# Full-width final products in the 64-wide gated recurrences

## The chip, the cores and the metric

The kernel runs on one NeuronCore of a Trainium2 chip. The metric is the time of one execution of the whole program on the device in microseconds (us). It is compared as the median of several runs.

## The reference, cut to what matters

The program computes two transformer blocks for 512 tokens and 256 context tokens at width 1024. The first has a recurrence with 4 heads of width 128 (`hgrn2`), the second block has two layers, each with a gated linear recurrence with 4 heads of width 64 in both directions. For each head the reference runs, chunk by chunk:

```python
new_state = (jnp.exp(b_last[:, :, 0, :])[..., None] * state
             + jnp.einsum('bhsk,bhsv->bhkv', kc * jnp.exp(b_last - b), vc))
a = jnp.einsum('bhtk,bhsk,bhtsk->bhts', qc, kc, jnp.exp(diff))
o = (jnp.einsum('bhts,bhsv->bhtv', a, vc)
     + jnp.einsum('bhtk,bhkv->bhtv', qc * jnp.exp(b), state))
```

The change concerns the last line only: the output `o` of a head is the product of its scores `a` with its values, plus the product of its decayed queries with the state before the chunk. All of it is in 32-bit floats.

## The kernel before

Everything is kept feature-major: a tile has 128 features as partitions and the tokens along it. Two heads of width 64 share one 128-partition tile. A "unit" is one such pair of heads in one direction, so a layer has 4 units: two head pairs forward (u = 0, 1), then the same two backward (u = 2, 3). In the first block a unit is a single head of width 128 (`nsub` 1), and there are 8 units. In the second block `nsub` is 2. Layer 0 of it computes outputs for all 768 tokens, in 6 chunks of 128; layer 1 computes them for 512 tokens, in 4 chunks.

`pe_unit`, `dve_unit` and `act_unit` are the same unit as TensorE (PE), VectorE (DVE) and ScalarE (ACT) see it. Each engine's instructions run in the order in which the code writes them, and semaphores tie them together. For a unit TensorE does, in this order:

- the plain scores of each head (L974), one PSUM place for each head; DVE keeps their diagonal in the tile `P` (L1162)
- the state additions of 5 chunks (L983); DVE makes from them the 5 states `S` (L1176 to L1183), keeping only the blocks of `S` in which a head meets itself
- seven levels of decayed scores (L998); ACT or DVE puts each level's part into `P` (L1071, L1156). After each level come projection tiles of the next unit (`ahead`, L455)
- `head()`: the transposes of the next unit's keys (L955), read by ACT (L1047)
- the **final products** (L1015 and L1018): for each chunk and each head, values times `P`, and state times decayed queries (`eq`; `eq` shares its memory with `lf`, so rows name it u_eq or u_lf), added up in PSUM. They wait until DVE has put the last level into `P`. DVE then copies the sum to `oacc` (L1207, forward) or adds it (L1209, backward)

A matmul of 32-bit floats is recorded as two rows of the trace ("records"). The final products of a unit in layer 0 are 6 chunks x 2 heads of L1015 and 5 x 2 of L1018, which is 22 matmuls and 44 records; in layer 1 they are 4 x 2 and 4 x 2, 16 matmuls and 32 records. Before, each of these matmuls loads 64 columns of weights (its head's own values or state columns), and the two heads write to rows 0 to 63 and 64 to 127 of one PSUM place, with the heads alternating inside the loop over chunks.

There are two PSUM places for all of this work ("misc" places). They are taken strictly in turn. Before a place is written, PE waits on `misc_free` for the reader of its last content, and `misc_done` tells readers that it is full. Only one `misc_done` count is given for the final products of a unit.

Of the kernel before, what the change touches and what calls it, by code (L numbers as in the profile page):

```python
# [17 lines left out]
ALU = mybir.AluOpType  # L18
# [7 lines left out]
P = 128  # L26
# [5 lines left out]
CH = P  # L32
# [11 lines left out]
HD = 64  # L44
# [94 lines left out]
def build(nc, ins, out):  # L139
# [4 lines left out]
    with ExitStack() as ctx:  # L144
# [145 lines left out]
        def mslot(s):  # L290
            return ps[:, 2 + s, :]
# [12 lines left out]
        def semaphore(name):  # L304
            return ctx.enter_context(nc.semaphore(name))
# [4 lines left out]
        misc_done = semaphore("misc_done")  # L310
# [77 lines left out]
        misc_free = [semaphore(f"misc_free{s}") for s in range(2)]  # L388
# [538 lines left out]
        def halves(ap, b):  # L927
            return ap.rearrange("p (n h b) -> p n h b", h=2, b=b)
# [16 lines left out]
        def chunk_order(bw):  # L945
            return (5, 4, 3, 2, 1, 0) if bw else (4, 5, 0, 1, 2, 3)
# [13 lines left out]
        def pe_unit(pe, tally, U, q, k, vt, nsub, toks, ktok_ready, ahead, head):  # L960

            nch = toks // CH
            bw = U["bw"]
            order = chunk_order(bw)

            items = [(0, j) for j in range(nsub)]
            for j in range(nsub):
                r = slice(j * HD, (j + 1) * HD) if nsub == 2 else slice(0, P)
                place = tally.place("misc_done")
                pe.wait_ge(misc_free[place], tally.free("misc_done"))  # L970
                m = mslot(place)
                for c in range(nch):
                    cc = slice(c * CH, (c + 1) * CH)
                    last = pe.matmul(m[:, cc], k[r, cc], q[r, cc], start=True, stop=True)  # L974
                last.then_inc(misc_done, 1)
                tally.passed("misc_done")

            pe.wait_ge(*ktok_ready)
            place = tally.place("misc_done")
            pe.wait_ge(misc_free[place], tally.free("misc_done"))  # L980
            m = mslot(place)
            for c in order[:5]:
                last = pe.matmul(m[:, c * P:(c + 1) * P], U["ktok"][:, c * P:(c + 1) * P], vt(c),  # L983
                                 start=True, stop=True)
            last.then_inc(misc_done, 1)
            tally.passed("misc_done")
            for li in range(len(LEVELS)):
                pe.wait_ge(z_ready, tally.next("z_ready", 2))
                Z = U["Z"][:, li % 2, :]
                queries = halves(Z, LEVELS[li])  # L990
                place = tally.place("misc_done")
                pe.wait_ge(misc_free[place], tally.free("misc_done"))
                m = mslot(place)
                per = HD // LEVELS[li]
                for c in range(nch):
                    for j in range(nsub):
                        r = slice(j * HD, (j + 1) * HD) if nsub == 2 else slice(0, P)
                        last = pe.matmul(m[:, j * NX + c * HD:j * NX + (c + 1) * HD], Z[r, c * CH:(c + 1) * CH],  # L998
                                         queries[r, c * per:(c + 1) * per, 0 if bw else 1, :], start=True, stop=True)
                last.then_inc(misc_done, 1)  # L1000
                tally.passed("misc_done")
                ahead(li)
            place, pairs_read = tally.place("misc_done", 1), tally.read("misc_done")
            ktok_next = head()

            pe.wait_ge(misc_free[place], pairs_read)
            place = tally.place("misc_done")
            pe.wait_ge(misc_free[place], tally.free("misc_done"))
            m = mslot(place)
            for c in range(nch):  # L1010
                cc = slice(c * CH, (c + 1) * CH)
                at_order = order.index(c)
                for j in range(nsub):
                    f = slice(j * HD, (j + 1) * HD) if nsub == 2 else slice(0, P)
                    last = pe.matmul(m[f, cc], vt(c)[:, f], U["P"][:, j, cc], start=True, stop=False,  # L1015
                                     skip_group_check=True)
                    if at_order > 0:
                        last = pe.matmul(m[f, cc], U["S"][:, at_order, f], U["eq"][:, cc], start=False, stop=True,  # L1018
                                         skip_group_check=True)
            last.then_inc(misc_done, 1)  # L1020
            tally.passed("misc_done")
            return ktok_next

        def act_decays(act, tally, U, scale):
# [11 lines left out]
        def act_level(act, tally, U, li, toks, scale):  # L1036
            act.wait_ge(ex_in, tally.next("ex_in", 2))
            x = U["ex"][li % 3][:, 0:toks]
            act.activation(x, x, ACT.Exp, scale=scale).then_inc(ex_out, 1)
            act.wait_ge(ex_out, tally.next("ex_out"))  # L1040
# [9 lines left out]
        def act_unit(act, tally, U, nsub, toks, scale, ahead):  # L1050
            tally.passed("misc_done", nsub + 1)
            at_level = []
            for li in range(len(LEVELS)):
                if li:
                    act_level(act, tally, U, li, toks, scale)
                at_level.append((tally.take("misc_done"), tally.now("misc_done"), tally.read("misc_done")))
                if li - 2 in BLOCK_LEVELS:
                    act_put(act, tally, U, li - 2, nsub, toks, *at_level[li - 2])
                ahead(li)
            tally.passed("misc_done")  # L1060

        def act_put(act, tally, U, li, nsub, toks, ms, done, read):

            b, bw, nch = LEVELS[li], U["bw"], toks // CH
            act.wait_ge(misc_done, done)
            for n in range(HD // b):
                keys = slice((2 * n + bw) * b, (2 * n + bw + 1) * b)
                queries = (2 * n + 1 - bw) * b
                dst = U["P"].rearrange("p j (c t) -> p j c t", t=CH)[keys, :, :, queries:queries + b]
                src = mslot(ms).rearrange("p (j c t) -> p j c t", j=2, t=HD)[keys, 0:nsub, 0:nch, n * b:(n + 1) * b]  # L1070
                ins = act.activation(dst, src, ACT.Copy)  # L1071
                if n < HD // b - 1:
                    ins.then_inc(act_step, 1)
                    act.wait_ge(act_step, tally.next("act_step"))
            ins.then_inc(misc_free[ms], 1)
            act.wait_ge(misc_free[ms], read)
# [49 lines left out]
        def dve_unit(dve, tally, U, q, k, nsub, toks, oacc, ahead, head):  # L1126


            bw = U["bw"]
            d = 1 if bw else 0  # L1130
            nch = toks // CH
            order = chunk_order(bw)
# [26 lines left out]
            for j in range(nsub):  # L1159
                ms = tally.take("misc_done")  # L1160
# [8 lines left out]
            ms = tally.take("misc_done")  # L1169
            dve.wait_ge(misc_done, tally.now("misc_done"))  # L1170
            add = mslot(ms)
            for n_, c in enumerate(order[:5]):
# [7 lines left out]
                if n_ == 0:  # L1180
                    ins = dve.tensor_copy(dst, src)
                else:
                    ins = dve.scalar_tensor_tensor(out=dst, in0=U["S"][:, n_, :], scalar=U["dec"][:, c:c + 1], in1=src,  # L1183
                                                   op0=ALU.mult, op1=ALU.add)
# [16 lines left out]
            put(nl - 1)  # L1201
            if head is not None:
                tally.take("misc_done")
            ms = tally.take("misc_done")
            dve.wait_ge(misc_done, tally.now("misc_done"))
            if not bw:
                ins = dve.tensor_copy(oacc, mslot(ms)[:, 0:toks])  # L1207
            else:
                ins = dve.tensor_tensor(oacc, mslot(ms)[:, 0:toks], oacc, ALU.add)  # L1209
            ins.then_inc(misc_free[ms], 1)  # L1210
            dve.wait_ge(misc_free[ms], tally.read("misc_done"))

        def pe_head_norm(pe, tally, count, n, groups, columns, squares, between):
            pe.wait_ge(nsq_ready, tally.next("nsq_ready", count))
# [668 lines left out]
        def pe_gla(pe, tally, toks):  # L1885
# [23 lines left out]
            for u in range(4):  # L1909
                t = u % 2  # L1910

                def ahead(li, nxt=u + 1):
                    pe_between(pe, tally, (with_ctx or nxt == 4,) * 2, li)
                    if nxt < 4 and li == 1:
                        pe_gate(pe, tally, nxt)

                def head(nxt=u + 1):
                    return pe_unit_head(pe, tally, unit(u2, nxt, 2, 2, toks)) if nxt < 4 else None

                ktok_ready = pe_unit(pe, tally, unit(u2, u, 2, 2, toks), gq[:, t, :], gk[:, t, :],  # L1920
                                     lambda c, t=t: vtok2[:, c, t * P:(t + 1) * P], 2, toks, ktok_ready, ahead, head)
# [887 lines left out]
```

## Time and profile before

| What | us |
|---|---|
| Median of 3 runs | 3655.6 |
| Lowest, highest of them | 3639.12, 3664.45 |
| The profiled execution, its own time | 3648.18 |
| Its span, first to last instruction | 3646.2 |
| PE matmuls busy | 3391.7 (93%) |
| DVE busy | 2027.2 (56%) |
| ACT busy | 1147.7 (31%) |

TensorE's granted clock over the whole profiled execution was 0.966 of full speed. In the page's slices the gated recurrences of the second block's layers lie at about 1770 to 2030 us and 2870 to 3100 us, and the recurrences of the first block at about 800 to 1080 us. A line such as L1015 is a line of the kernel before. "128*64" in a row is the part of TensorE's array that a matmul fills: rows of the array (contraction) times columns (weights' columns).

### The profile page before, as it was taken

How to read it: one execution, taken by the hardware profiler on the slowest of the kernel's cores; microseconds unless marked ns; L12 is line 12 of the kernel's file. 1: busy time of each engine (PE TensorE's matmuls, PEld its weight loads, DVE VectorE, ACT ScalarE, POOL GpSimd, SP SyncE). 2: the span in 40 equal slices, each digit the busy share in tenths (PEclk: the TensorE clock that was granted, in tenths of full speed). 3: DMA queues.
4: the chain of work that ended last, by engine and by line, in shares of the span. 5: the costliest groups of instructions: out<-in, count | busy, mean ns of one | idle time of the engine just before them, and what ended most of it. 6: DMA issues, size and time to landing. Idle time of an engine off the chain costs nothing.

```text
span 3646.2 us, 49244 instructions
## 1 busy us (share of the span) xinstructions
PE 3391.7 (93%) x18408; PEld 2791.0 (77%) x18408; DVE 2027.2 (56%) x3181; ACT 1147.7 (31%) x1540; POOL 129.4 (4%) x64
## 2 busy tenths in 40 slices
PE   5799999999989989999988889999999988899998
PEld 2388888888778768887777667888888767678887
DVE  5756342548856558874468463653433466653334
ACT  1221211345531233224333263311212343543222
POOL 2100000000000000000111100000000111100000
PEclk9999999999989999999989899999999988999999
DMA  5334332411122234553200202233322211113232
GB/s 199 106 115 139 115 138 69 148 60 36 42 98 73 92 118 173 190 179 104 79 30 23 76 1 70 93 138 116 127 92 67 74 41 35 47 47 98 89 101 92
DMA packets 101862, 339.95 MB, mean 93 GB/s; under 512 B 10287, under 2 KB 21423, under 8 KB 100240
## 3 DMA queue, kind: packets, MB, share of 16 engines
q1 hardware_dynamic: 82760, 301.90, 24.7%
q10 hardware_dynamic: 18952, 36.01, 2.8%
q8 instruction: 99, 1.62, 0.2%
q14 instruction: 51, 0.42, 0.0%
HBM read 323.71 MB, written 14.16 MB: 93 GB/s over the span
## 4 chain that ended last, share of the span: by engine, by line
PE 76%; DVE 13%; ACT 5%; issue 3%; DMA 2%; ACTq 0%; POOL 0%; DVEq 0%; SPq 0%
PE ps L413 61%; PE ps L455 3%; PE ps L439 2%; PE ps L998 2%; ACT pr L2227 1%; DVE u_P L1156 1%; PE ps L1688 1%; PE ps L974 1%; PE ps L1675 1%; ACT pT L2236 1%; PE ps L1015 1%; DVE u_Z L1140 1%; DMA raw<-in_mod_stream 1%; DMA hyena_k<-fst 1%; PE ps L2163 1%
## 5 line engine op out<-in xcount | busy, mean ns | idle before, releaser
L413 PE MATMUL ps<-xx_hi,wr_hi 128*128 128x512 f32 x1728 | 683.9, 396 | 0.5 <-ACT ff_gate L812 0.4
L413 PE MATMUL ps<-xx_hi,wr_lo 128*128 128x512 f32 x1728 | 680.9, 394 | 0.0
L413 PE MATMUL ps<-xx_lo,wr_hi 128*128 128x512 f32 x1728 | 678.7, 393 | 0.0
L495 ACT ACTIVATE wr_hi<-raw 128x1024 fp32r<-128x1024 f32 x388 | 411.6, 1061 | 603.9 <-PE ps L413 552.6
L505 DVE TENSOR_TENSOR wr_lo<-raw,wr_hi 128x1024 fp32r<-128x1024 f32 x348 | 426.0, 1224 | 101.4 <-ACT wr_hi L495 70.5
L860 DVE TENSOR_TENSOR ff_raw<-ps,ff_gate 128x768 f32<-128x768 f32 (+1 forms) x88 | 72.6, 825 | 585.5 <-PE ps L413 580.5
L413 PEld LDWEIGHTS ps<-xx_hi,wr_hi 128*128 128x128 f32 x1728 | 325.9, 189 | 76.1 <-issue 2.9
L413 PEld LDWEIGHTS ps<-xx_lo,wr_hi 128*128 128x128 f32 x1728 | 325.6, 188 | 71.6 <-issue 0.2
L413 PEld LDWEIGHTS ps<-xx_hi,wr_lo 128*128 128x128 f32 x1728 | 325.6, 188 | 71.0
L549 DVE CUSTOM_DVE_ANT_0 ps<-raw,cb 128x1024 f32<-128x1024 f32 x240 | 295.2, 1230 | 51.0 <-DMA raw<-in_mod_stream 34.6
L413 PE MATMUL ps<-hid_hi,wr_hi 128*128 128x512 f32 (+1 forms) x1056 | 317.7, 355 | 3.8 <-DVE H L915 2.1
L413 PE MATMUL ps<-hid_hi,wr_lo 128*128 128x512 f32 (+1 forms) x1056 | 319.1, 356 | 0.0
L413 PE MATMUL ps<-hid_lo,wr_hi 128*128 128x512 f32 (+1 forms) x1056 | 317.1, 354 | 0.0
L915 DVE SCALAR_TENSOR_TENSOR H<-ps,hgv,H 128x512 f32 (+3 forms) x168 | 105.9, 658 | 245.0 <-PE ps L413 238.3
L413 PE MATMUL ps<-xc_hi,wr_lo 128*128 128x256 f32 x816 | 230.1, 282 | 0.0
L413 PE MATMUL ps<-xc_lo,wr_hi 128*128 128x256 f32 x816 | 229.4, 281 | 0.0
L413 PE MATMUL ps<-xc_hi,wr_hi 128*128 128x256 f32 x816 | 228.1, 279 | 0.0
L819 ACT ACTIVATE hid_hi<-ff_raw 128x768 f32 (+1 forms) x88 | 65.2, 740 | 510.4 <-DVE ff_raw L860 510.2
L413 PEld LDWEIGHTS ps<-hid_hi,wr_hi 128*128 128x128 f32 x1056 | 174.4, 188 | 36.3 <-DVE hid_lo L867 2.6
L2440 POOL TENSOR_TENSOR wr_lo<-raw,wr_hi 128x1024 fp32r<-128x1024 f32 x40 | 96.1, 2404 | 2877.5 <-ACT wr_hi L495 2877.5
L413 PEld LDWEIGHTS ps<-hid_hi,wr_lo 128*128 128x128 f32 x1056 | 173.8, 188 | 28.3
L413 PEld LDWEIGHTS ps<-hid_lo,wr_hi 128*128 128x128 f32 x1056 | 173.1, 188 | 28.9
(379 smaller groups left out, 5245.4 us busy)
## 6 DMA issues: line engine op xcount, KB each, us to landing
raw<-in_stream SPq DMA_DIRECT2D x392, 512.0 KB, 3.5
raw<-in_mod_stream SPq DMA_DIRECT2D x168, 512.0 KB, 4.4
hK<-hyena_k ACTq DMA_DIRECT2D x4, 1152.0 KB, 6.0
h_kept<-H ACTq DMA_DIRECT2D x2, 2048.0 KB, 9.2
hyena_k<-fst ACTq DMA_DIRECT2D x14, 256.0 KB, 10.5
H<-in_h ACTq DMA_DIRECT2D x1, 3072.0 KB, 16.2
h_kept<-H ACTq DMA_DIRECT2D x1, 3072.0 KB, 11.1
H<-h_kept ACTq DMA_DIRECT2D x1, 3072.0 KB, 10.0
```

What stands on the lines that cost most here:

```text
L413: last = pe.matmul(gslot(slot)[:, col:col + n], w, rhs[part], start=(bi == 0 and pi == 0), stop=(bi == len(blocks) - 1 and pi == 2))
L439: last = pe.matmul(gslot(slots[t])[:, col:col + n], w, rhs[part], start=(k == 0 and pi == 0), stop=(k == steps - 1 and pi == 2))
L455: last = pe.matmul(gslot(slot)[:, col:col + n], w, rhs[part], start=(k == 0 and pi == 0), stop=(k == KC - 1 and pi == 2))
L495: act.activation(wr_hi[:, s, :], raw[:, s % RAW, :], ACT.Copy).then_inc(tile_hi, 1)
L505: dve.tensor_tensor(wr_lo[:, s, :], raw[:, s % RAW, :], wr_hi[:, s, :], ALU.subtract).then_inc(tile_lo, 1)
L549: ins = dve.tensor_tensor_reduce(out=product, in0=raw[:, RAW + place, :], in1=cb[:, v, :], scale=1.0, scalar=0.0, op0=ALU.mult, op1=ALU.ad ...
L819: act.activation(hid[0][:, bass.ds(i * 2 + q, 1), 0:n], ff_raw[:, q:q + 1, 0:n], ACT.Copy).then_inc(hhi_ready, 1)
L860: dve.tensor_tensor(ff_raw[:, q, 0:n], gslot(slot)[:, 0:n], ff_gate[:, q, 0:n], ALU.mult).then_inc(slot_free[slot], 1)
L915: ins = dve.scalar_tensor_tensor(out=H[:, bass.ds(m, 1), a:b], in0=gslot(slot)[:, a:b].unsqueeze(1), scalar=hgv[:, bass.ds(m, 1), v], in1= ...
L974: last = pe.matmul(m[:, cc], k[r, cc], q[r, cc], start=True, stop=True)
L998: last = pe.matmul(m[:, j * NX + c * HD:j * NX + (c + 1) * HD], Z[r, c * CH:(c + 1) * CH], queries[r, c * per:(c + 1) * per, 0 if bw else ...
L2440: nc.gpsimd.tensor_tensor(wr_lo[:, s, :], raw[:, s % RAW, :], wr_hi[:, s, :], ALU.subtract).then_inc(tile_lo, 1)
```

## The change

The loop over heads moves outside the loop over chunks. Each head's final products get a PSUM place of their own. Their weights are the whole 128 columns: the values of both heads, and all of `S`. So a head's place holds 128 rows, of which the 64 rows of the head are its output, and the other 64 rows (the other head's values weighted with this head's scores) are read by nobody. DVE then reads 64 rows out of the one place and 64 out of the other, in two instructions where there was one. For `nsub` 1 (the first block) nothing is altered.

```diff
             pe.wait_ge(misc_free[place], pairs_read)
-            place = tally.place("misc_done")
-            pe.wait_ge(misc_free[place], tally.free("misc_done"))
-            m = mslot(place)
-            for c in range(nch):
-                cc = slice(c * CH, (c + 1) * CH)
-                at_order = order.index(c)
-                for j in range(nsub):
-                    f = slice(j * HD, (j + 1) * HD) if nsub == 2 else slice(0, P)
-                    last = pe.matmul(m[f, cc], vt(c)[:, f], U["P"][:, j, cc], start=True, stop=False,
-                                     skip_group_check=True)
+            for j in range(nsub):
+                place = tally.place("misc_done")
+                pe.wait_ge(misc_free[place], tally.free("misc_done"))
+                m = mslot(place)
+                for c in range(nch):
+                    cc = slice(c * CH, (c + 1) * CH)
+                    at_order = order.index(c)
+                    last = pe.matmul(m[:, cc], vt(c), U["P"][:, j, cc], start=True, stop=False, skip_group_check=True)
                     if at_order > 0:
-                        last = pe.matmul(m[f, cc], U["S"][:, at_order, f], U["eq"][:, cc], start=False, stop=True,
+                        last = pe.matmul(m[:, cc], U["S"][:, at_order, :], U["eq"][:, cc], start=False, stop=True,
                                          skip_group_check=True)
-            last.then_inc(misc_done, 1)
-            tally.passed("misc_done")
+                last.then_inc(misc_done, 1)
+                tally.passed("misc_done")
...
-            ms = tally.take("misc_done")
-            dve.wait_ge(misc_done, tally.now("misc_done"))
-            if not bw:
-                ins = dve.tensor_copy(oacc, mslot(ms)[:, 0:toks])
-            else:
-                ins = dve.tensor_tensor(oacc, mslot(ms)[:, 0:toks], oacc, ALU.add)
-            ins.then_inc(misc_free[ms], 1)
-            dve.wait_ge(misc_free[ms], tally.read("misc_done"))
+            for j in range(nsub):
+                f = slice(j * P // nsub, (j + 1) * P // nsub)
+                ms = tally.take("misc_done")
+                dve.wait_ge(misc_done, tally.now("misc_done"))
+                if not bw:
+                    ins = dve.tensor_copy(oacc[f], mslot(ms)[f, 0:toks])
+                else:
+                    ins = dve.tensor_tensor(oacc[f], mslot(ms)[f, 0:toks], oacc[f], ALU.add)
+                ins.then_inc(misc_free[ms], 1)
+                dve.wait_ge(misc_free[ms], tally.read("misc_done"))
```

In `act_unit` the count of passed places grows by `nsub` where it grew by 1, and nothing else on ACT is altered.

How the order of the instructions changes is seen at the end of a unit on TensorE. Before, at the end of the first unit of layer 0 (here "64x128" is the PSUM area that is written, rows by tokens; the first rows are the next unit's key transposes; `vtok` are the values, and chunk c and head j follow each other as c0 j0, c0 j1, c1 j0, ...):

```order
L955 MATMUL ps<-ident,u_ktok 128x128 [waits misc_free0,ke_ready]
L955 MATMUL ps<-ident,u_ktok 128x128 x5
L1015 MATMUL ps<-u_P,vtok_161 64x128 [waits misc_free1]
L1018 MATMUL ps<-u_eq,u_S 64x128
L1015 MATMUL ps<-u_P,vtok_161 64x128
...
L1018 MATMUL ps<-u_eq,u_S 64x128
L974 MATMUL ps<-gq,gk 128x128 [waits misc_free0]
L974 MATMUL ps<-gq,gk 128x128 x5
L974 MATMUL ps<-gq,gk 128x128 [waits misc_free1]
L974 MATMUL ps<-gq,gk 128x128 x5
```

Both heads' products stand in one run behind one wait. The same place in the changed kernel (L1015 is L1014 there, L1018 is L1016):

```order
L955 MATMUL ps<-ident,u_ktok 128x128 [waits misc_free0,ke_ready]
L955 MATMUL ps<-ident,u_ktok 128x128 x5
L1014 MATMUL ps<-u_P,vtok_161 128x128 [waits misc_free1]
L1016 MATMUL ps<-u_eq,u_S 128x128
...
L1014 MATMUL ps<-u_P,vtok_161 128x128 x2
L1016 MATMUL ps<-u_eq,u_S 128x128
L1014 MATMUL ps<-u_P,vtok_161 128x128 [waits misc_free0]
L1016 MATMUL ps<-u_eq,u_S 128x128
...
L974 MATMUL ps<-gq,gk 128x128 [waits misc_free1]
L974 MATMUL ps<-gq,gk 128x128 x5
L974 MATMUL ps<-gq,gk 128x128 [waits misc_free0]
L974 MATMUL ps<-gq,gk 128x128 x5
```

The number of matmuls is the same. The second head's products have a wait of their own, for the place out of which ACT reads the transposed keys, and the next unit's scores now wait for the readers of the two heads' outputs, one each.

The same place on DVE, before:

```order
L1156 COPY_PREDICATED u_P<-masks,ps 128x768 [waits misc_done,dve_step]
L1207 COPY oacc_162<-ps 128x768 [waits misc_done,misc_free1]
L1162 TENSOR_TENSOR u_P<-ps,ident 128x768 [waits misc_done,misc_free1]
L1162 TENSOR_TENSOR u_P<-ps,ident 128x768 [waits misc_done,misc_free0]
L1140 TENSOR_TENSOR u_Z<-u_ex_154,gk 128x6x64 [waits ex_out,misc_free1]
```

Here one copy empties the final products' place, ahead of the next unit's two score tiles. In the changed kernel:

```order
L1154 COPY_PREDICATED u_P<-masks,ps 128x768 [waits misc_done,dve_step]
L1207 COPY oacc_162<-ps 64x768 [waits misc_done,misc_free1] x2
L1160 TENSOR_TENSOR u_P<-ps,ident 128x768 [waits misc_done,misc_free0]
L1160 TENSOR_TENSOR u_P<-ps,ident 128x768 [waits misc_done,misc_free1]
L1138 TENSOR_TENSOR u_Z<-u_ex_154,gk 128x6x64 [waits ex_out,misc_free0]
```

One copy of 128 rows has become two of 64 rows, and each waits for its own head's products.

## Rows read from the trace of the kernel before

**Rows 1.** The page: busy time of each engine, and the chain that ended last.
```profile
PE 3391.7 (93%) x18408; PEld 2791.0 (77%) x18408; DVE 2027.2 (56%) x3181; ACT 1147.7 (31%) x1540; POOL 129.4 (4%) x64
PE 76%; DVE 13%; ACT 5%; issue 3%; DMA 2%; ACTq 0%; POOL 0%; DVEq 0%; SPq 0%
```

**Rows 2.** Groups by line and form: records (xcount), busy us, mean ns, idle before.
```profile
L1015 PE MATMUL ps<-u_P,vtok 128*64 128x128 f32 x160 | 22.6, 351 | 9.4 <-DVE u_P L1156 9.4
...
L1018 PE MATMUL ps<-u_eq,u_S 128*64 128x128 f32 x72 | 10.7, 358 | 0.0
...
L1018 PE MATMUL ps<-u_lf,u_S 128*64 128x128 f32 x72 | 9.9, 335 | 0.0
```

**Rows 3.** Chain of waits, layer 0, end of unit 0: start us, us, what.
```profile
1878.77 1.88 DVE u_P L1156
1880.64 0.14 issue
1880.78 0.45 PE ps L1015 x4
...
1883.42 2.73 PE ps L974 x23
...
1886.25 0.97 DVE u_P L1162
```

**Rows 4.** PE in order of time, same stretch: start us, us, line, array part, records.
```profile
1881.02 0.42 PE L1018 MATMUL ps<-u_eq,u_S 128*64 128x128 f32 x4
1881.23 0.44 PE L1015 MATMUL ps<-u_P,vtok 128*64 128x128 f32 x4
...
1882.98 0.44 PE L1018 MATMUL ps<-u_eq,u_S 128*64 128x128 f32 x4
1883.35 2.79 PE L974 MATMUL ps<-gq,gk 64*128 64x128 f32 x24
```

**Rows 5.** PE and DVE in order of time, first block (128 columns), end of a unit.
```profile
838.85 0.46 PE L1015 MATMUL ps<-u_P,vtok 128*128 128x128 f32 x2 [0.69 <-DVE u_P L1156]
839.15 0.39 PE L1018 MATMUL ps<-u_eq,u_S 128*128 128x128 f32 x2
...
840.49 0.39 PE L1018 MATMUL ps<-u_eq,u_S 128*128 128x128 f32 x2
...
840.98 0.69 DVE L1207 COPY oacc<-ps 128x512 f32<-128x512 f32 x1 [2.28 <-PE ps L1018]
```

**Rows 6.** PE in order of time: 64-column matmuls of one head; then of alternating halves.
```profile
2200.31 1.25 PE L2188 MATMUL ps<-pT,avt 128*64 128x128 f32 x8
...
3105.66 1.97 PE L594 MATMUL ps<-ident,inv 128*64 128x128 f32 x32
```

**Rows 7.** DVE in order of time: `oacc` copies and sums, layer 0 and layer 1.
```profile
1883.53 0.96 DVE L1207 COPY oacc<-ps 128x768 f32<-128x768 f32 x1 [2.90 <-PE ps L1018]
1885.06 0.96 DVE L1162 TENSOR_TENSOR u_P<-ps,ident 128x768 f32<-128x768 f32 x1 [0.57 <-PE ps L974]
...
3012.48 0.69 DVE L1207 COPY oacc<-ps 128x512 f32<-128x512 f32 x1 [3.96 <-PE ps L1018]
...
3087.43 0.69 DVE L1209 TENSOR_TENSOR oacc<-ps,oacc 128x512 f32<-128x512 f32 x1 [3.94 <-PE ps L1018]
```

**Rows 8.** PE in order of time, layer 1, last unit: its first final product.
```profile
3085.30 0.45 PE L1015 MATMUL ps<-u_P,vtok 128*64 128x128 f32 x4
```

**Rows 9.** ACT in order of time: the copy of the transposed keys, layer 1.
```profile
3007.50 0.81 ACT L1047 ACTIVATE u_ktok<-ps 128x768 f32<-128x768 f32 x1 [1.84 <-PE ps L955]
```

**Rows 10.** Stretches: us, busy us (records) of each engine, PEclk, DMA share, GB/s.
```profile
1925.80:1929.10 3.30, 3.30 (x33) 3.01 (x29) 0.00 (x0) 0.73 (x1) 2.34 (x1) 0.50 0.02 5
1970.10:1973.50 3.40, 3.40 (x33) 3.07 (x30) 0.01 (x1) 0.70 (x1) 2.34 (x1) 0.50 0.02 5
2970.30:2977.00 6.70, 5.80 (x43) 5.10 (x43) 2.18 (x3) 3.10 (x4) 2.35 (x1) 0.50 0.00 0
3007.80:3028.20 20.40, 19.53 (x103) 16.05 (x104) 11.52 (x30) 6.04 (x10) 2.35 (x1) 0.50 0.09 27
3048.80:3052.10 3.30, 3.18 (x30) 3.21 (x32) 0.00 (x0) 2.07 (x3) 1.08 (x1) 0.50 0.02 5
```

**Rows 11.** Chain of waits, layer 1, end of unit 1, at the low clock.
```profile
3008.67 0.70 PE ps L1015 x4
...
3011.10 0.43 PE ps L1018 x4
...
3015.40 2.43 PE ps L983 x10
```

More of the change, by code:

```diff
@@ L1059, in act_unit @@
                 ahead(li)
-            tally.passed("misc_done")
+            tally.passed("misc_done", nsub)
         def act_put(act, tally, U, li, nsub, toks, ms, done, read):
```

## The prediction

> **What bounds the kernel now.** I read the page first. TensorE is busy for 93% of the span, and 76% of the chain that ended last is TensorE's work [rows 1]: what lengthens TensorE's work on the chain lengthens the run, unless it was waiting there anyway. Next the groups by line, for what the change touches. The 64-column final products of the second block's recurrences are 160 + 72 + 72 = 304 records, and their matmuls wait for nothing but DVE's last put into `P` [rows 2]. Then the chain at the end of a unit [rows 3]: DVE puts the last level into `P`, 0.14 us later the first final product starts, after the last one the next unit's scores (L974) follow, and then DVE's L1162. No piece of other work stands between them. So a microsecond more in the final products is a microsecond more in that unit's chain. In a layer's last unit the same holds with DVE's `oacc` sum as the next step: DVE has waited 3.94 us for the products there [rows 7].
>
> **What the matmuls cost.** The question is what a record costs with 64 columns and with 128. Records overlap, so their mean duration (351 ns) says little; the distance from start to start is what counts. In unit 0 of layer 0 four records of L1018 start at 1881.02 and the last four at 1882.98, with 36 records in between: 1.96 / 36 = 0.0544 us for a record [rows 4]. In the first block the same two lines run with 128 columns. There 12 records lie between 839.15 and 840.49: 1.34 / 12 = 0.1117 us [rows 5]. So 128 columns cost about twice as much for a record.
>
> Why the 64-column ones are fast can be read from two other lines [rows 6]. L2188 has 64 columns too, but all its matmuls go to the half of one head: 8 records take 1.25 us. A single record lasts about 0.39 - 0.11 = 0.28 us [rows 5], so that is 0.97 / 7 = 0.14 us from start to start, a small break included. L594 alternates between the halves: 32 records take 1.97 us, 1.69 / 31 = 0.055 us each. So narrowness alone gives nothing. The saving comes from two neighbours that use different halves of the columns and run side by side. The final products before do just that, since the loop over heads is the inner one. The change takes it away: each matmul fills all columns, so nothing can run beside it. Half of the rows that it computes are thrown away, and the count of matmuls stays.
>
> The Trainium skill, "TensorEngine Tiling (Array Packing)", performance considerations, says that a stationary operand of 64 columns allows two column tiles and up to twice the speed, which speaks against this change; by an exact factor of two the extra would be 304 x 0.0544 = 16.5 us. Another of its pages, "TensorE: Matmul & The Clock Gate", section on the back-to-back issue gap, gives about 81 ns for each matmul with 128 moving columns in a stream with weight loads. By that figure the extra would be an estimated 304 x (0.081 - 0.0544) = 8 us, but the 0.1117 us measured for these very operands [rows 5] speaks against it.
>
> **The sum.** I take each unit from its first final product to the start of DVE's read. In the first block that is 840.98 - 838.85 = 2.13 us for 16 records, which is 16 x 0.1117 = 1.79 plus 0.34 us at both ends [rows 5].
> - Layer 0, 44 records: before 1883.53 - 1880.78 = 2.75 us [rows 3, 7]. After 44 x 0.1117 + 0.34 = 5.25 us. Extra 2.50 us for each of 4 units: 10.0 us.
> - Layer 1, 32 records: before 3087.43 - 3085.30 = 2.13 us [rows 7, 8]. After 32 x 0.1117 + 0.34 = 3.91 us. Extra 1.78 us for each of 4 units: 7.1 us.
> - DVE's additional read: one more copy of 0.96 us in layer 0 and 0.69 us in layer 1 for each unit (half the partitions, but as many elements in each, so I take the full duration). The first head's copy runs while TensorE is at the second head's products. DVE has been idle for 2.90 and 3.96 us before its copy [rows 7], so it costs nothing. Without that cover it would be 4 x 0.96 + 4 x 0.69 = 6.6 us. The second head's copy stands where the only one stood.
> - New wait of the second head's products, for ACT to have read the transposed keys: ACT ends that at 3007.50 + 0.81 = 3008.31 [rows 9], before even the first product of that unit starts, at 3008.67 [rows 11]; the second head comes 1.8 us or more later. Zero.
> - The next unit's scores: the first head's now wait for the first head's copy, which is over long before; the second head's wait for the last copy, as before. In layer 0 that copy ends at 1884.49, and the first head's 12 score records, started at 1883.35, end at about 1884.7 [rows 4, 7]. Zero.
>
> Sum: +17.1 us at full clock, all on the chain.
>
> **The clock.** Some of these units run at the lower of the two clocks (granted 0.50, 1.2 GHz). In five of the eight a low stretch falls on or starts in the final products: 3.3, 3.4, 6.7, 20.4 and 3.3 us [rows 10], each after a wait of TensorE for DVE. There a 64-column record takes 0.43 / 4 = 0.107 us [rows 11]. If a stretch ends when it does now, the products left at its end run at full clock, and the extra of the unit is the same 2.5 or 1.8 us. If the low clock lasted through all final products, each record would cost more. The nearest row with 128 columns at that clock is L983 with 2.43 / 10 = 0.243 us [rows 11], so the upper bound is 304 x (0.243 - 0.107) = 41 us. The lower bound is that the denser work of TensorE brings the full clock back at once: the five stretches are 37.1 us together, so half of that, 18.6 us, can come back at most, and the sum is 17.1 - 18.6 = -1.5 us. I take 17, since the waits that come ahead of the low stretches are not changed, and five units show that the clock falls there.
>
> **The profiled execution** took 3648.18 us, so it would become 3665.3. It lies 7.4 us under the median of 3655.6. The four times shown (3664.45, 3655.6, 3639.12, 3648.18) have a mean of 3651.8 us. I take that as the base: 3651.8 + 17.1 = 3669 us.
>
> **The rivals.**
> - Forecast, **slightly slower**, +8 to +30 us: for it stand rows 3 to 6. Chance 0.79.
> - **The clock pays it back.** Wider products keep TensorE's clock up, and the low stretches, the one of 20.4 us above all, end sooner. In that stretch TensorE was busy for 19.53 of 20.40 us with narrow products, scores and level products, and stayed at 0.50 [rows 10], which is for this rival. Against it: three others end at 3.3 or 3.4 us, in which TensorE ran hardly anything but narrow products. Result -1.5 to +7 us, around 3650 to 3659 us. Chance 0.10.
> - **No cost of width:** the wide products pass as fast as the narrow ones, because something other than the halves sets the pace. Rows 5 and 6 are against it. Result 0 to +1 us, 3652 us. Chance 0.03.
> - **Slower by over 1%:** the longer units shift the rest so that more of them end in a long low stretch like the one of 20.4 us. One of these costs 20.4 / 2 = 10.2 us where TensorE is the bound. It decides from two more of them: 17.1 + 20.4 = 37.5 us, 3689 us. Chance 0.07. For it: such a stretch exists once, with no visible reason other than the gap ahead of it. Against it: seven of eight units have none.
>
> What a measurement of this kernel tells from no change is about 1%, 37 us, and the four times above spread over 25 us. The forecast lies inside. So: within 1% 0.91 (the first three cases less a little for chance), slower by over 1% 0.07, faster by over 1% 0.02, since no case reaches it and only the scatter of runs could. The range goes from the clock's rival, 3650, to just above the two long stretches, 3692.
>
> **What would show it.** In the trace after: 304 records with 128*128 for the second block's final products, at 0.112 us from start to start at full clock; 5.2 us from the first product to the start of the last `oacc` read in layer 0, 3.9 us in layer 1 at full clock; the first head's `oacc` copy inside the second head's products; no idle of TensorE between the two heads; L974 directly behind. If the distances stay at 0.055 us, the reading of the two halves is wrong. If the products take their 5.2 us but the recurrence stages (1830 to 2020 and 2935 to 3090 us) grow by less than 10 us together, look at the granted clock in them. If they grow by more than 25 us, look there too, and at waits for `misc_free` on TensorE between the heads.

## The result

The changed kernel has a median of 3664.02 us over 20 runs (3648.98 to 3678.88), the kernel before 3655.73 us over 20 runs (3639.12 to 3668.13). The ratio on record is 1.0033, with a 95% interval of 1.002 to 1.0046: about 12 us slower, between 7 and 17. (It isn't the ratio of the two medians, which are 8.3 us apart; all effects below are given by the recorded ratio and its interval.) The forecast was 3669 us, within 1%, slightly slower, with a sum of +17.1 us. The measured time is inside the range and the effect has the sign of the forecast, but the sum lies just above the interval, which ends at 16.8 us. What the change does per instruction came out as forecast. What reached the total is about two thirds of the sum.

The final products of the end of unit 0 in layer 0, PE in order of time, in the changed kernel (start us, us, engine, line, array part, records, idle before):

```profile
1891.47 0.46 PE L1014 MATMUL ps<-u_P,vtok 128*128 128x128 f32 x2 [1.76 <-DVE u_P L1154]
1891.77 0.39 PE L1016 MATMUL ps<-u_eq,u_S 128*128 128x128 f32 x2
1891.99 0.39 PE L1014 MATMUL ps<-u_P,vtok 128*128 128x128 f32 x2
...
1893.78 0.39 PE L1016 MATMUL ps<-u_eq,u_S 128*128 128x128 f32 x2
1894.00 0.39 PE L1014 MATMUL ps<-u_P,vtok 128*128 128x128 f32 x2
...
1896.23 0.39 PE L1016 MATMUL ps<-u_eq,u_S 128*128 128x128 f32 x2
1896.55 2.68 PE L974 MATMUL ps<-gq,gk 64*128 64x128 f32 x23
```

Where a step of 0.22 us held four records [rows 4], it now holds two: 0.111 us a record. From 1891.77 to 1896.23 are 40 records, 4.46 / 40 = 0.1115 us. Between the first head's last product (1893.78) and the second head's first (1894.00) there is the ordinary step and no gap, so the second head's new wait costs nothing. The next unit's scores (L974) follow directly.

DVE in the same stretch:

```profile
1894.27 0.95 DVE L1207 COPY oacc<-ps 64x768 f32<-64x768 f32 x1 [2.95 <-PE ps L1016]
1896.73 0.96 DVE L1207 COPY oacc<-ps 64x768 f32<-64x768 f32 x1 [1.51 <-PE ps L1016]
1898.26 0.96 DVE L1160 TENSOR_TENSOR u_P<-ps,ident 128x768 f32<-128x768 f32 x1 [0.57 <-PE ps L974]
```

The first copy lies inside the second head's products. A copy of 64 partitions takes as long as one of 128 (0.96 us, [rows 7]). From the first product to the last copy it is now 1896.73 - 1891.47 = 5.26 us, where it was 2.75 us.

The granted clock at the end of unit 0 in layer 1 was low in both kernels. There a wide record takes twice its time:

```profile
2989.65 0.77 PE L1014 MATMUL ps<-u_P,vtok 128*128 128x128 f32 x2 [0.87 <-DVE u_P L1154]
2990.21 0.63 PE L1016 MATMUL ps<-u_eq,u_S 128*128 128x128 f32 x2
...
2994.05 0.63 PE L1014 MATMUL ps<-u_P,vtok 128*128 128x128 f32 x2
...
2994.80 0.39 PE L1014 MATMUL ps<-u_P,vtok 128*128 128x128 f32 x2
2995.03 0.39 PE L1016 MATMUL ps<-u_eq,u_S 128*128 128x128 f32 x2
...
2995.79 0.93 PE L974 MATMUL ps<-gq,gk 64*128 64x128 f32 x6
```

18 records from 2990.21 to 2994.05 take 3.84 us, 0.213 us each (a narrow one took 0.107 there, [rows 11]). From 2994.80 on the clock is full again and the step falls from 0.43 to 0.22 us.

The whole program by stretches (start and end, length, PE busy (records), granted clock of TensorE as a share of full speed, DMA share, GB/s). The fourth line is layer 0's recurrence, from its first final product to its last `oacc` read, and the sixth is layer 1's. Before:

```profile
0.00:838.85 838.85, 768.89 (x3950) 0.98 0.34 120
838.85:1041.00 202.15, 188.35 (x1188) 0.99 0.13 40
1041.00:1880.78 839.78, 786.23 (x3786) 0.96 0.36 120
1880.78:2017.94 137.16, 121.69 (x1090) 0.94 0.08 24
2017.94:2971.97 954.03, 900.20 (x5138) 0.97 0.25 84
2971.97:3087.43 115.46, 101.61 (x754) 0.86 0.09 28
3087.43:3646.00 558.57, 524.72 (x2504) 0.97 0.25 79
```

and after:

```profile
0.00:848.55 848.55, 778.16 (x3951) 0.98 0.34 118
848.55:1053.90 205.35, 191.61 (x1188) 0.98 0.13 39
1053.90:1891.47 837.57, 783.23 (x3786) 0.97 0.36 120
1891.47:2038.25 146.78, 131.20 (x1090) 0.94 0.08 23
2038.25:2989.65 951.40, 898.20 (x5138) 0.96 0.25 84
2989.65:3111.58 121.93, 104.94 (x754) 0.91 0.08 27
3111.58:3668.90 557.32, 523.40 (x2504) 0.97 0.25 80
```

The two stretches with changed code grew by 9.6 and 6.5 us, together 16.1 us. The two profiled executions differ by 22.7 us, and the rest lies where no code was changed: +9.7 us ahead of the first recurrence, +3.2 us in the first block's recurrence, and -6.1 us in the three others. So two single traces can't give the effect on the total to better than some 10 us. The stretch is the better thing to compare, and even that needs more than one trace, as the experiments show.

### The profile page after: what moved, and what is told of

It is laid out like the page before. It is cut to its first block, busy times and chain, and to the rows that moved or that the text cites. A ratio compares the mean times of both kernels' runs of the same rounds, so it can differ in the third digit from the quotient of the medians.

```text
span 3668.9 us, 49260 instructions
## 1 busy us (share of the span) xinstructions
PE 3410.7 (93%) x18408; PEld 2804.6 (76%) x18408; DVE 2032.2 (55%) x3189; ACT 1147.7 (31%) x1540; POOL 129.4 (4%) x64
## 4 chain that ended last, share of the span: by engine, by line
PE 77%; DVE 12%; ACT 5%; issue 3%; DMA 2%; ACTq 0%; POOL 0%; DVEq 0%; SPq 0%
PE ps L413 61%; PE ps L455 3%; PE ps L439 2%; PE ps L998 2%; ACT pr L2225 1%; DVE u_P L1154 1%; PE ps L1014 1%; PE ps L1686 1%; PE ps L1016 1%; PE ps L974 1%; PE ps L1673 1%; ACT pT L2234 1%; DVE u_Z L1138 1%; DMA hyena_k<-fst 1%; ACT wr_hi L495 1%
```

## The experiments

Three theories were tested first. **A, alternation:** the narrow products were fast because neighbours used different halves of the columns. **B, width:** 128 columns of weights cost more by themselves. **C, places and waits:** the second place, its wait and the second read are the cost.

**The order alone.** Heads apart, each with its place, as in the change, but 64 columns as before:

```diff
-                    last = pe.matmul(m[:, cc], vt(c), U["P"][:, j, cc], start=True, stop=False, skip_group_check=True)
+                    last = pe.matmul(m[f, cc], vt(c)[:, f], U["P"][:, j, cc], start=True, stop=False, skip_group_check=True)
```

(against the changed kernel; likewise for `S`).

> The heads in the outer loop and a PSUM place for each head, as in the changed kernel, but with weights of 64 columns as before. Theory A (alternation): narrow products are fast only because neighbours use different halves of the columns; with the heads apart they are not. Distance from start to start 0.109 us a record at full clock, first product to last oacc read about 5.2 us in layer 0 and 3.9 us in layer 1 at full clock, time as the changed kernel, +8 to +17 us against before. Theory B (width): 128 columns of weights cost more by themselves; then this kernel keeps 0.055 us a record and comes out within 3 us of before. Theory C (places and waits): the cost is the second place, its wait and the second read; then +8 us or more while the records stay at 0.055 us.

Measured: ratio 1.0063 (1.0038 to 1.0088), about +23 us (+14 to +32). PE in order of time, end of unit 0 in layer 0:

```profile
1886.85 0.38 PE L1017 MATMUL ps<-u_eq,u_S 128*64 128x128 f32 x2
1887.06 0.38 PE L1015 MATMUL ps<-u_P,vtok 128*64 128x128 f32 x2
...
1888.37 0.66 PE L1015 MATMUL ps<-u_P,vtok 128*64 128x128 f32 x6
1888.81 0.44 PE L1017 MATMUL ps<-u_eq,u_S 128*64 128x128 f32 x4
1889.09 0.38 PE L1015 MATMUL ps<-u_P,vtok 128*64 128x128 f32 x2
```

Narrow matmuls that follow each other in the same half take 0.109 us a record (two in 0.22 us), just what wide ones take. Only where one head ends and the other begins do 10 records stand in 0.72 us (1888.37 to 1889.09), since there the halves differ: the second head's first products run beside the first head's last. Theory B falls, A stands. The time is somewhat above the +8 to +17 us that were expected. This unit takes 4.72 us from its first product to the start of the last copy, against 5.26 us in the change, so the surplus isn't from the pace of the products. The granted clock was lower: the timed runs had a mean of 0.9652, the kernel before 0.9667 in its runs on the same chip, and layer 1's recurrence in this trace had 0.86. That the clock is all of the surplus isn't shown.

**Width with the old alternation.** 128 columns, heads alternating inside the loop over chunks, into two places (against the changed kernel, cut; each head's count is given at its last chunk):

```diff
+            places = []
+            for j in range(nsub):
+                places.append(tally.place("misc_done"))
+                pe.wait_ge(misc_free[places[j]], tally.free("misc_done"))
+                tally.passed("misc_done")
             for c in range(nch):
...
                 for j in range(nsub):
+                    m = mslot(places[j])
+                    last = pe.matmul(m[:, cc], vt(c), U["P"][:, j, cc], start=True, stop=False,
```

> Weights of 128 columns, but the heads alternate inside the loop over chunks as before, into two places. Theory A: width fills both halves, so alternation is of no use: 0.112 us a record, as the changed kernel; and the first head's oacc read is no longer covered by the second head's products, which adds about 1.0 us a unit in layer 0 and 0.75 in layer 1, 7 us in all: +17 + 7 = +24 us in the trace, +15 to +24 us timed. Theory B: the same. Theory C: +8 us or so, with records at 0.055 us.

Measured: 1.007 (1.0044 to 1.0095), +26 us (+16 to +35). DVE in order of time, end of unit 0 in layer 0, and then PE there:

```profile
1882.11 1.95 DVE L1212 COPY oacc<-ps 64x768 f32<-64x768 f32 x2 [4.91 <-PE ps L1021]
```

```profile
1882.07 0.39 PE L1021 MATMUL ps<-u_eq,u_S 128*128 128x128 f32 x2
1883.12 1.04 PE L974 MATMUL ps<-gq,gk 64*128 64x128 f32 x7 [0.67 <-DVE oacc L1212]
```

Both copies now stand one behind the other at the end, and TensorE waits 0.67 us for the first of them before it can write scores. So the order that the change chose, one head after the other, is what makes its additional copy free. In the whole trace TensorE waited 3.4 us for such copies, in six units (the last unit of a layer has no scores behind it); in the changed kernel it waited for none. That is less than the 7 us expected, since the first copy starts as soon as its own head is done, just as the other head's last products are issued. The timed difference between this kernel and the changed one is 12 us, within the scatter of both, so the timed runs don't size the cover.

**Two places with narrow alternating products.** As the last one, with the columns `f` of the head:

> Products as before (64 columns, heads alternating), but each head into a PSUM place of its own, so that DVE reads twice and the new waits are there. Theory A and B: 0.055 us a record, and the additional read uncovered, about +7 us. Theory C: +8 to +12 us, as much as the changed kernel.

Measured: 1.0031 (1.0008 to 1.0054), +11 us (+3 to +20), an interval that holds the +7 us of theories A and B as well as the +8 to +12 us of C. The records have their old pace, and the uncovered copy is there:

```profile
1888.45 0.66 PE L1018 MATMUL ps<-u_P,vtok 128*64 128x128 f32 x8
1888.89 0.44 PE L1021 MATMUL ps<-u_eq,u_S 128*64 128x128 f32 x4
1890.38 1.82 PE L974 MATMUL ps<-gq,gk 64*128 64x128 f32 x17 [1.05 <-DVE oacc L1212]
```

A group of eight in 0.44 us is 0.055 us a record. In this trace TensorE waited 5.5 us for such copies, in six units. So two places without the cover cost something too, by another mechanism, and by the timed runs perhaps as much as the change did. For the changed kernel theory C is wrong: its records have lost their pace, and no wait of this kind is found in it.

**The changed kernel again.**

> The changed kernel once more, for a second trace and more times. All theories: +8 to +17 us. Open is what the stretches at the low clock do: if the wider products keep the clock up, the recurrence stages of the second block's layers (first final product to the last oacc read in each) hold less low clock than before; by the forecast they hold as much, and the stages grow by 16 to 18 us together.

Measured: 1.0037 (1.0013 to 1.0062), +14 us. The interval is +5 to +23 us, in agreement with the first measurement. Its two stretches took 147.1 and 121.8 us, as in the first trace of it (146.78 and 121.93).

Two theories were then left for the gap between the sum and the time. **D, the clock pays back:** wide products one after the other shorten the low clock in layer 1. **E, scatter:** they don't, and the differences in the low clock between traces are chance. (In a table of stretches the time at the low clock can be read off, since the granted clock is either full or half: it is twice the missing share of the stretch.)

**One layer at a time.** The heads apart and wide only where the layer has 768 tokens, or only where it has 512:

```diff
+            apart = nsub == 2 and toks == NT
+            for part in range(2 if apart else 1):
...
+                    for j in ((part,) if apart else range(nsub)):
+                        f = slice(j * HD, (j + 1) * HD) if nsub == 2 and not apart else slice(0, P)
```

> The change in layer 0 only; layer 1 as before. Theory D (pace and clock): 128-column records cost 0.112 instead of 0.0545 us, and the wide products one head after the other also shorten the stretches at the low clock in layer 1, which is why the changed kernel costs less than its units' 18 us. Then this kernel pays its 10 us in full: +8 to +12 us, layer 1's low clock about 32 to 35 us as before. Theory E (scatter): the low clock in layer 1 is chance, and the two traces of the changed kernel with 22 us are no sign; then layer 0 alone gives about 10 of the 13 us measured, the same number, but layer 1's low clock may be anything.

> The change in layer 1 only. Theory D: its units grow by 7 to 9 us, but layer 1's stretches at the low clock shrink from about 32 to about 22 us, which gives some 5 us back: +1 to +5 us in all, mean granted clock of the timed executions above that of before by 0.001 to 0.002. Theory E: +7 to +9 us, and the mean granted clock as before.

Measured: layer 0 alone 1.001 (0.9992 to 1.0028), +4 us (-3 to +10); layer 1 alone 1.0011 (0.9996 to 1.0026), +4 us (-2 to +9). Together they give 8 us, in agreement with the 12 to 14 us of the whole within their intervals. The middle value of layer 0 alone is below the +8 to +12 us expected, that of layer 1 alone lies where D expected it (+1 to +5 us) and below E's +7 to +9 us, but both intervals are wide enough to hold either. On the granted clock D had expected more for layer 1 alone, by 0.001 to 0.002, and E no change. The mean of its 12 runs was 0.9684, that of the kernel before 0.9661.

**The kernel before again.**

> The kernel before once more, for a second trace. Theory D: low clock in layer 1's recurrence (first final product to last oacc read) again 30 to 36 us. Theory E: anything from 15 to 40 us.

Layer 1's recurrence by stretch, in the kernel before, the same kernel again, the one with only layer 0 changed, the changed kernel, again, and the one with only layer 1 changed:

```profile
2971.97:3087.43 115.46, 101.61 (x754) 0.86 0.09 28
```

```profile
2980.00:3091.60 111.60, 95.54 (x754) 0.92 0.10 29
```

```profile
2980.20:3095.60 115.40, 101.53 (x754) 0.86 0.09 28
```

```profile
2989.65:3111.58 121.93, 104.94 (x754) 0.91 0.08 27
```

```profile
2991.90:3113.70 121.80, 104.87 (x754) 0.91 0.09 27
```

```profile
2971.20:3092.70 121.50, 104.57 (x754) 0.91 0.09 27
```

The time at the low clock is 0.14 x 2 x 115.5 = 32 us in the first, but 0.08 x 2 x 111.6 = 18 us in the same kernel on another execution, where D had expected 30 to 36 us. So the change doesn't lower the clock's share below what the unchanged code can have. But the third trace with layer 1 unchanged has 32 us again, and even the same long low stretch as [rows 10] (kernel with only layer 0 changed):

```profile
3016.00:3036.40 20.40, 19.55 (x104) 0.50 0.09 27
```

The three traces with layer 1 changed all have 0.09 x 2 x 122 = 22 us and no such stretch. With 32, 18 and 32 us on one side and 22, 22 and 22 us on the other, three traces each don't decide between D and E.

The timed runs lean towards D. The changed kernel again had a mean granted clock of 0.9688 over its 12 runs, the kernel before 0.9667 over 31 on the same chip, and layer 1 alone had it higher too, as said above. Over the whole run 0.0021 is 0.0021 x 2 x 3655 = 15 us less at the low clock. What a microsecond less of it gives back can be estimated: 0.5 us at most, and by the two traces of the kernel before (115.46 - 111.60) / (32 - 18) = 0.28 us. That would be an estimated 4 to 8 us, enough for the gap between the sum and the time. Against it: the next kernel below had 0.9684 as well and wasn't faster, and the kernel before alone had means from 0.9661 to 0.9691 on different chips. So D isn't shown, and isn't refuted.

Averaged over the traces, layer 1's stretch grows from 114.2 us (3 traces of unchanged code) to 121.7 us (3 of changed code), +7.6 us. Layer 0's went from 138.6 us (137.16, 135.8, 139.2 and 142.1 us) to 145.9 us (146.78, 147.1 and 143.9 us), +7.4 us. Together they give +15 us. The unchanged ones scatter by several us, so the sum of 17.1 us isn't excluded by this either.

**Work in the gap ahead.** To see whether TensorE's idle time ahead of the final products is what lowers the clock there, the kernel before got useless matmuls in layer 1 in all units but the last, while TensorE waits for the next unit's keys:

```diff
+            if nsub == 2 and toks == NX and not U["last"]:
+                spare = tally.place("misc_done")
+                pe.wait_ge(misc_free[spare], tally.free("misc_done"))
+                for _ in range(9):
+                    pe.matmul(mslot(spare)[:, 0:P], ident[:, :], ident[:, :], start=True, stop=True)
```

> The kernel before, with 9 more matmuls (identity times identity, 128 columns, into the free PSUM place, read by nobody) in units 0 to 2 of layer 1, in the wait for the next unit's keys. They take about 2 us where TensorE has nothing to do for 2 to 3.5 us, so they cost nothing by themselves. Theory D: activity ahead of the final products keeps the clock up: layer 1's low clock falls from 32 us to under 20, -3 to -8 us against before. Rival: the low clock does not hang on this gap, or the fillers push the transposes back: 0 to +3 us.

Measured: 1.0003 (0.9981 to 1.0024), no gain in the total. In the trace the low clock is less. PE in order of time, and layer 1's stretch:

```profile
2974.57 2.17 PE L1009 MATMUL ps<-ident 128*128 128x128 f32 x18
2976.76 0.88 PE L956 MATMUL ps<-ident,u_ktok 128*128 128x128 f32 x6
2978.90 0.45 PE L1021 MATMUL ps<-u_P,vtok 128*64 128x128 f32 x4 [1.26 <-DVE u_P L1162]
```

```profile
2978.90:3088.80 109.90, 97.58 (x790) 0.95 0.09 30
```

All four units' final products ran at full clock, the low clock fell to 0.05 x 2 x 110 = 11 us, and the stretch is 4.3 us shorter than the mean of the unchanged ones, in one trace. In the three traces of unchanged code eight of the nine units concerned met the low clock and one didn't, so three out of three at full clock is a sign and no proof. In layer 0, where nothing was altered, the same trace had a granted clock of 0.90 over 142.1 us, 28 us of low clock against 16 us in the first trace of the kernel before. The interval of the timed runs (-7 to +9 us) is too wide to see so little, so whether it helps the total is open, and it isn't a version that has been shown to beat the kernel before.

**Four times over.** To lift the cost of a record out of the scatter, the final products were computed four times in each of the second block's units. The same line was changed in the kernel before, in the changed kernel and in the one with the order alone:

```diff
-            for c in range(nch):
+            for c in list(range(nch)) * (4 if nsub == 2 else 1):
```

> The kernel before with the final products of the second block's units done four times over (the same sums each time, so 912 records more). Theory A: narrow and alternating, 0.0545 us a record: 912 x 0.0545 = +50 us against before, if nothing covers them and the clock does as now; +42 to +55 us. If they run at 0.11 us each: +100 us.

> The changed kernel with its final products done four times over. 912 more records of 128 columns at 0.112 us: +102 us on top of the changed kernel's +12, so +114 us against before and 64 us more than the narrow kernel done four times over needs; less by up to 15 us if the longer dense stretches bring the full clock back sooner: +95 to +115 us.

> 64 columns, the heads one after the other, four times over. Theory A: 0.109 us a record as soon as neighbours use the same half: +99 us on top of its own +20, less what the two heads still overlap where one ends and the other starts (about 8 records a unit at half price, 0.4 us): +95 to +120 us, as the wide kernel. Theory B (width): as the narrow alternating kernel, +50 us.

Measured, each against the kernel before: narrow and alternating 1.0149 (1.0108 to 1.019), +54 us; wide, heads apart 1.0358 (1.0333 to 1.0383), +131 us; narrow, heads apart 1.0311 (1.0286 to 1.0335), +113 us. For the 912 additional records that is 54 / 912 = 0.060 us narrow and alternating, (131 - 12) / 912 = 0.130 us wide and (113 - 23) / 912 = 0.099 us narrow and apart, each with the scatter of 4 runs (the intervals are +-15, +-9 and +-9 us, that is 0.01 to 0.02 us a record). The wide kernel, at +122 to +140 us, is above its expected +95 to +115 us. Its four runs had a mean granted clock of 0.967 and the seven of the kernel before 0.969, so part of the surplus may be the clock; that isn't shown. The traces hold the finer number: DVE's first copy in unit 0 of layer 0 comes at

```profile
1886.18 0.96 DVE L1207 COPY oacc<-ps 128x768 f32<-128x768 f32 x1 [10.10 <-PE ps L1018]
```

in the narrow kernel, whose products began at 1876.22: 9.96 us, 7.21 more than once over, for 132 records 0.0546 us. In the wide one the last copy,

```profile
1912.13 0.96 DVE L1207 COPY oacc<-ps 64x768 f32<-64x768 f32 x1 [8.88 <-PE ps L1016]
```

stands 19.99 us behind its first product (1892.14), 14.73 more for 132 records, 0.1116 us each. With the products at this size the total is clear: a record costs about twice as much, by width or by lost alternation, and the two kernels without alternation lie near each other, far from the one with it.

## Why the prediction was right, and where it was off

- **A record costs twice as much.** Right: 0.1115 us against a forecast of 0.1117, and 0.0546 against 0.0544 with alternation. The reason given, that neighbours in different halves run side by side, is shown by the order-only kernel, in which narrow products lose the speed, and get it back for ten records at the seam between the heads. The step of 0.14 us that was read from L2188 for neighbours in one half is 0.109 us in these products.
- **The factor of two.** The Trainium skill, "TensorEngine Tiling (Array Packing)", theoretical speedup, gives up to 2x where the small dimension is 64 or less. The traces agree for neighbours that alternate halves (0.109 / 0.055); with neighbours in the same half the narrow products gained nothing (0.109 against 0.1115 us).
- **Units of layer 0, +2.50 us each, 10.0 us.** Right: from the first product to the last copy 5.26, 6.85, 6.64 and 5.18 us, against 2.75, 4.40, 4.30 and 2.78 us before, +9.7 us.
- **Units of layer 1, +1.78 us each, 7.1 us.** Too small in these two traces: 6.32, 6.65, 5.34 and 3.84 us against 3.81, 3.81, 3.63 and 2.13 us, +8.8 us. The two last units grew by 1.71 us each, near the forecast. The first two grew by 2.51 and 2.84 us. The step that missed is "the extra of the unit is the same" if the low stretch ends when it does now. In the first of these units it did end when it did before, 5.0 us behind the first product: at 2977.0 [rows 10] with the first product at 2971.97, and now at 2994.7 with the first product at 2989.65. But the narrow products were all done by then, in 3.8 us, while the additional time of the wide ones still fell into it, at 0.213 us a record. The work behind won most of this back: from the start of L974 to the start of L983 it took 2978.37 - 2975.61 = 2.76 us before, partly at the low clock, and now 2997.89 - 2995.79 = 2.10 us, at full clock. A sum over the units alone doesn't see that.
- **The upper bound, 41 us.** A wide record at the low clock takes 0.213 us, and not the 0.243 us read from L983, so the bound would have been 304 x (0.213 - 0.107) = 32 us.
- **DVE's second read, the second head's wait, the scores' waits: nothing.** Right: the first copy stands inside the second head's products, no gap between the heads, L974 starts at once. The price named for the lost cover was 6.6 us for all eight units. In the kernels with uncovered copies TensorE waited 3.4 us (wide) and 5.5 us (narrow) for them in the six units that have scores behind them, so it was near for the narrow products and too high for the wide ones.
- **All of it arrives in the total.** This is the step that was off: sum 17.1 us, units 18.5 us in the traces, stretches 16.1 us in the first pair of traces and 15 us averaged over all, timed 12 us (7 to 17) and 14 us (5 to 23). Some 2 to 3 us come back inside the stretches, behind the final products. Layer 1's stretch without its four units was 102.1, 100.4 and 102.1 us in the three traces of unchanged code and 99.8 us in each of the three of changed code. The rest, 3 us, is within the interval of the timed runs. Whether it is real isn't settled: 20 runs of each kernel leave 5 us open either way, and no run located it.
- **The forecast of 3669 us** lies 5 us above the measured 3664 us, closer than its parts. By the medians the base of 3651.8 us, a mean of four times, was 3.9 us too low, and the sum was 8.8 us above the difference of 8.3 us. The two errors cancel in part, and that is luck.
- **The clock's rival** was given 0.10 and -1.5 to +7 us. Its result didn't come: the time is +12 us (7 to 17). Its mechanism, in a smaller size, stays open (theory D). The stretch of 20.4 us, which spoke for it, came in two of three executions with layer 1 unchanged and in none of three with it changed, while the third unchanged one had 18 us of low clock in layer 1 without any change.
- **The rival of slower by over 1%** needed two more such stretches. None came in any of the three traces with layer 1 changed. The rival without a cost of width is refuted: the record costs 0.1115 us.

## What to carry to other kernels

Two matmuls that fill half of TensorE's columns each are cheap only while neighbours in the instruction stream use different halves. The inner loop should be the one that changes the half. Where each matmul fills all columns anyway and outputs go into places of their own, they are written one after the other, so that the first one's read hides behind the second one's products. And a low stretch of the clock has to be followed to its end: what is added inside it is paid at the low clock, and what is pushed out behind it runs at the full one. In a kernel whose runs scatter over some 30 us (0.8%), size a cost of 0.3% by the starts in the trace and by repeating the part, and look at a second trace of the kernel before, before a stretch at the low clock is taken as its property or as chance.

## What the runs showed of the hardware

- Matmuls with 64 columns of weights and 128 rows: 0.109 us a record in the same half, 0.0546 us when halves alternate, at full clock. With 128 columns it is 0.1115 us. At the 1.2 GHz level the alternating ones take 0.107 us and the wide ones 0.213 us.
- The order of issue is not the order of start at a seam, in the kernel with narrow products and the heads apart: a narrow product of one half starts beside the last products of the other (10 records in 0.72 us, where the same count takes 1.09 us on either side of it).
- DVE's copy out of PSUM takes 0.96 us for 64x768 and for 128x768, and 0.68 to 0.69 us for 64x512 and for 128x512.
- The same program had 32 us at the low clock in one stretch in one execution and 18 us in another (115.5 and 111.6 us long). The timed runs of one kernel had mean granted clocks of 0.9667, 0.9661 and 0.9691 on three chips.
- With 18 records of useless matmuls in TensorE's gap the following final products ran at full clock in all of the three units that had them, in one trace; without them one of nine such units did.
